# First weight piece in two loads, a mask by a product, decode value pages in mid-kernel, weight low parts on VectorE

**Trace summary.** How to read it: one execution, slowest core, us unless ns; L and a number is a source line. 1 busy time by engine, 2 the same in 40 slices (tenths; PEclk the granted TensorE clock), 3 DMA queues, 4 the chain that set the end, 5 groups by cost and what they waited for, 6 DMA issues and landing times.

```text
span 521.2 us, 9324 instructions; the slowest of 8 cores (515.2 to 521.2 us)
## 1 busy us (share of the span) xinstructions
PE 500.0 (96%) x4152; PEld 491.7 (94%) x4152; DVE 162.5 (31%) x342; ACT 106.7 (20%) x209; POOL 79.1 (15%) x70
## 2 busy tenths in 40 slices
PE   6999999999999999999999999499999999999995
PEld 6999999999999999899999999389999999999994
DVE  2645455255340311223022053163231101101154
ACT  1334322022242401102121233021001101000033
POOL 2313334013010100101010260850000000000000
PEclk9799999999999999999999999899999999999998
DMA  7599434815120420403018399976888888989601
GB/s 213 197 319 319 171 139 144 264 42 179 65 82 1 161 82 1 162 0 127 36 58 157 91 301 260 291 230 224 274 283 284 308 280 294 308 280 298 238 1 42
DMA packets 16925, 93.92 MB, mean 180 GB/s; under 512 B 3060, under 2 KB 4212, under 8 KB 6772
## 3 DMA queue, kind: packets, MB, share of 16 engines
q1 hardware_dynamic: 15028, 87.76, 52.0%
q0 software_dynamic: 1280, 4.20, 2.7%
q10 hardware_dynamic: 576, 1.36, 0.9%
HBM read 91.72 MB, written 1.60 MB: 179 GB/s over the span
## 4 chain that ended last, share of the span: by engine, by line
PE 84%; issue 4%; POOL 3%; DMA 2%; POOLq 2%; ACT 1%; DVE 1%; ACTq 0%; DVEq 0%
PE acc L507 47%; PE pre L477 23%; PE pre L490 9%; DMA w_sb<-w_pieces 2%; POOLq L441 2%; POOL v_page_sb L436 1%; PE pre L610 1%; POOL v_page_sb L398 1%; POOL prob_sb L429 1%; ACT w_hi_sb L825 1%; DVE w_lo_sb L1037 0%; POOL w_lo_sb L393 0%; DVE sq_sum_sb L999 0%; PE m L541 0%; POOLq L296 0%
## 5 line engine op out<-in xcount | busy, mean ns | idle before, releaser
L507 PE MATMUL acc<-place_n_sb,w_sb 128*128 128x129 f32 (+1 forms) x928 | 110.8, 280 | 4.2 <-DMA w_sb<-w_pieces 4.2
L507 PEld LDWEIGHTS acc<-place_n_sb,w_sb 128*128 128x128 f32 x928 | 108.2, 195 | 4.4 <-issue 4.4
L477 PE MATMUL pre<-w_hi_sb,x_hi_sb 128*128 128x256 f32 (+1 forms) x336 | 96.2, 286 | 0.2 <-DVE w_lo_sb L1037 0.2
L477 PE MATMUL pre<-w_lo_sb,x_hi_sb 128*128 128x256 f32 (+1 forms) x336 | 94.4, 281 | 0.0
L477 PE MATMUL pre<-w_hi_sb,x_lo_sb 128*128 128x256 f32 (+1 forms) x336 | 94.3, 281 | 0.0
L477 PEld LDWEIGHTS pre<-w_hi_sb,x_hi_sb 128*128 128x128 f32 x336 | 63.2, 188 | 1.1 <-issue 1.1
L477 PEld LDWEIGHTS pre<-w_hi_sb,x_lo_sb 128*128 128x128 f32 x336 | 63.2, 188 | 0.0
L477 PEld LDWEIGHTS pre<-w_lo_sb,x_hi_sb 128*128 128x128 f32 x336 | 63.2, 188 | 0.0
L507 PE MATMUL acc<-place_a_sb,w_late_sb 128*128 128x129 f32 x352 | 40.1, 274 | 0.0
L507 PEld LDWEIGHTS acc<-place_a_sb,w_late_sb 128*128 128x128 f32 x352 | 39.7, 191 | 0.0
L393 POOL TENSOR_TENSOR w_lo_sb<-w_sb,w_hi_sb 128x1024 fp32r<-128x1024 f32 x8 | 18.9, 2365 | 130.1 <-ACT w_hi_sb L825 130.1
(11 more groups left out here) (278 smaller groups left out, 578.5 us busy)
## 6 DMA issues: line engine op xcount, KB each, us to landing
w_sb<-w_pieces SPq DMA_DIRECT2D x49, 1024.0 KB, 6.6
w_late_sb<-w_pieces SPq DMA_DIRECT2D x29, 1024.0 KB, 6.6
place_k_sb<-x_pre SPq DMA_DIRECT2D x7, 512.0 KB, 9.8
w_sb<-w_pieces ACTq DMA_DIRECT2D x1, 1024.0 KB, 12.8
h_sb<-x_own SPq DMA_DIRECT2D x1, 524.0 KB, 6.2
k_own<-place_k_sb SPq DMA_DIRECT2D x1, 258.0 KB
v_own<-own_sv_sb SPq DMA_DIRECT2D x1, 258.0 KB
c_end<-state_sb SPq DMA_DIRECT2D x1, 258.0 KB
```

The source lines that it names most:

```text
L477: mm = nc.tensor.matmul(pre[:, n % 2, 0:c], xp[:, k, j * P:(j + 1) * P], wp[:, k, 0:c], start=(k == 0 and part == 0), stop=(k == KD - 1 an ...
L507: mm = nc.tensor.matmul(acc[:, g % ACC, b * n:(b + 1) * n], weights(p)[:, tile, :], x, start=(starts and t == 0), stop=(ends and t == len( ...
```

**Timings so far.**

| what | value |
|---|---|
| median of 3 runs (lowest, highest) | 521.55 us (521.31, 522.82) |
| the profiled execution: its time, its span on core 3 | 522.9 us, 521.2 us |
| spans of the 8 cores | 515.2 to 521.2 us |
| TensorE busy | 500.0 us (96%) |
| VectorE, ScalarE, GpSimd busy | 162.5, 106.7, 79.1 us |
| HBM traffic | 179 GB/s over the span, 294 to 319 GB/s in the busiest slices |
| TensorE's wait for the first weights (line 507) | 4.2 us |
| TensorE's wait for `prob` (line 696) | 7.2 us, once |
| TensorE's wait at the key products (line 490) | 1.2 us, once |
| TensorE's wait for a low part by VectorE (line 477) | 0.2 us |
| low part of half a piece, 128x1024: GpSimd (line 393), VectorE (line 1037) | mean 2.37, 2.47 us |
| VectorE's product of the same shape in `prob` (line 1331) | 1.23 us |

**Task.**

```python
def stick_breaking(q, k, v, bias, q_pos, k_pos):
    z = (jnp.einsum('bqhd,bkhd->bhqk', q, k).astype(jnp.float32) * (SB_HEAD_DIM ** -0.5)
         + bias.astype(jnp.float32)[None, :, None, None])
    mask = k_pos[None, :] < q_pos[:, None]
    log_keep = jnp.where(mask, jax.nn.log_sigmoid(-z), 0.0)
    later = lax.cumsum(log_keep, axis=3, reverse=True) - log_keep
    a = jnp.where(mask, jnp.exp(jax.nn.log_sigmoid(z) + later), 0.0)
    return jnp.einsum('bhqk,bkhd->bqhd', a.astype(v.dtype), v)
...
pk = cache_k[li][page_table].reshape(Bs, past_len, SB_HEADS, SB_HEAD_DIM)
pv = cache_v[li][page_table].reshape(Bs, past_len, SB_HEADS, SB_HEAD_DIM)
```

**Modification.** The first piece is loaded in two halves at the head of the SyncE queue, the input goes to the ScalarE queue, the first window of earlier tokens is loaded after piece 2 and not after piece 1, and there are 16 warm-up products. VectorE computes both halves of every low part. The mask becomes a product accumulated on the scores (minus 1e30 where the key is not earlier than the query), so that the running product is one scan and GpSimd is out of the heads. The value pages go through the two key-page buffers once these are free, are weighed and added one by one, and their column sums move from the last head to the last value piece. The freed memory gives two more late weight buffers (6). The store of `conv_tail` is issued earlier.

```diff
-LATE = 4
+LATE = 6
-WINDOW_AFTER = (1, 3, 4, 5, 6, 7, 8)
+WINDOW_AFTER = (2, 3, 4, 5, 6, 7, 8)
-WARM_UP = 28
+WARM_UP = 16
...
-                sp.dma_start(h[:, :, :], io["x_own"]).then_inc(sem("x_in"), 16)
+                for half, landed in ((0, sem("first_half")), (1, w_landed[0])):
+                    tiles = slice(half * TILES // 2, (half + 1) * TILES // 2)
+                    sp.dma_start(weights(0)[:, tiles, :], io["w_pieces"][0].rearrange("p (t n) -> p t n", t=TILES)[:, tiles, :]).then_inc(landed, 16)
...
                     if ORDER[p] == ("mk", 0):
                         sp.dma_start(c_dec[:, :, :], io["c_old"]).then_inc(sem("c_in"), 16)
+                        sp.wait_ge(acc_read, GROUP["cc", 1] + 1)
+                        sp.dma_start(io["conv_tail"], conv_in[:, :, NX - 3:NX], allow_slow_non_contiguous=True).then_inc(sem("tail_stored"), 16)
...
-                    pool.wait_ge(sem("beta_ready"), n + 1)
-                    nc.gpsimd.affine_select(out=prob[:, T - P:T], in_=prob[:, T - P:T], compare_op=ALU.is_gt, fill=0.0, base=0,
-                                            pattern=[[-1, P]], channel_multiplier=1).then_inc(sem("beta_masked"), 1)
...
+                pool.wait_ge(sem("k_used"), PAGES)
+                for j in range(2):
+                    page_in("cache_v", k_page[:, j, :], j, sem(f"v_landed{j}"))
...
+                def value_page(j):
+
+                    page = k_page[:, j % 2, :].rearrange("p (h d) -> p h d", h=H)
+                    share = z_dec[:, j, :].unsqueeze(2).to_broadcast([P, H, P])
+                    pool.wait_ge(sem(f"v_landed{j % 2}"), 16 * (j // 2 + 1))
+                    if j == 0:
+                        nc.gpsimd.tensor_tensor(v_sum.rearrange("p (h d) -> p h d", h=H), page, share, ALU.mult).then_inc(sem("v_used"), 1)
+                    else:
+                        nc.gpsimd.tensor_tensor(page, page, share, ALU.mult)
+                        pool.drain()
+                        nc.gpsimd.tensor_tensor(v_sum, v_sum, k_page[:, j % 2, :], ALU.add).then_inc(sem("v_used"), 1)
+                    pool.wait_ge(sem("v_used"), j + 1)
+                    if j + 2 < PAGES:
+                        page_in("cache_v", k_page[:, j % 2, :], j + 2, sem(f"v_landed{j % 2}"))
+
+                pool.wait_ge(sem("prob_dec"), 1)
+                pool.wait_ge(sem("tail_stored"), 16)
+                for j in range(PAGES):
+                    value_page(j)
...
+                            if p == 0:
+                                pe.wait_ge(sem("first_half") if b == 0 else w_landed[0], 16)
...
+                        pe.wait_ge(sem("v_used"), PAGES)
+                        for n in range(H):
+                            nc.tensor.matmul(m2[:, P + n:P + n + 1], v_sum[:, n * P:(n + 1) * P], ones[:, 0:1], start=True, stop=True)
...
                     for half in range(2):
-                        mm = nc.tensor.matmul(pre[:, half, :], own["sq"][:, n, 0:P], kT[:, n, half * 512:(half + 1) * 512], start=True, stop=True)
-                    mm.then_inc(sem("z_ready"), 1)
+                        nc.tensor.matmul(pre[:, half, :], own["sq"][:, n, 0:P], kT[:, n, half * 512:(half + 1) * 512], start=True, stop=(half == 0))
+                    nc.tensor.matmul(pre[:, 1, 512 - P:512], neg_from[:, :], big_ident[:, :], start=False, stop=True).then_inc(sem("z_ready"), 1)
...
+                sc.dma_start(h[:, :, :], io["x_own"]).then_inc(sem("x_in"), 16)
                 sc.dma_start(params[:, :], io["params"]).then_inc(sem("params_in"), 16)
-                sc.dma_start(weights(0), io["w_pieces"][0].rearrange("p (t n) -> p t n", t=TILES)).then_inc(w_landed[0], 16)
...
+                def split_half(n, half):
+                    rows = slice(half * KD // 2, (half + 1) * KD // 2)
+                    dve.wait_ge(sem("w_rounded"), 2 * n + half + 1)
+                    nc.vector.tensor_tensor(w_lo[:, rows, 0:2 * P], by_k(PIECE[HEAVY_PIECES[n]])[:, rows, :], w_hi[:, rows, 0:2 * P].bitcast(F32),
+                                            ALU.subtract).then_inc(sem(f"w_split{half}"), 1)
...
-                    nc.vector.tensor_tensor_scan(left[:, T - P:T][:, ::-1], keep[:, T - P:T][:, ::-1], sum_to[:, ::-1], 1.0, ALU.mult, ALU.max)
-                    dve.drain()
-                    nc.vector.tensor_tensor_scan(left[:, 0:T - P][:, ::-1], keep[:, 0:T - P][:, ::-1], zero[:, :].to_broadcast([P, T - P]),
-                                                 left[:, T - P:T - P + 1], ALU.mult, ALU.max).then_inc(sem("left_ready"), 1)
-                    dve.wait_ge(sem("beta_masked"), n + 1)
+                    nc.vector.tensor_tensor_scan(left[:, 0:T][:, ::-1], keep[:, :][:, ::-1], zero[:, :].to_broadcast([P, T]), 1.0,
+                                                 ALU.mult, ALU.max).then_inc(sem("left_ready"), 1)
+                    dve.wait_ge(sem("beta_ready"), n + 1)
```

More of the change, by code:

```diff
@@ L202, in split_layer @@
         own = {n: sb("own_" + n, [P, H, NT]) for n in ("mq", "mk", "mv", "mo", "sq", "sv")}
-        place_c, conv_in = sb("place_c", [P, H * NX]), sb("conv_in", [P, H, NX])
+        place_c, place_t = sb("place_c", [P, H * NX]), sb("place_t", [P, H * NX])
+        conv_in = place_t[:, :].rearrange("p (h t) -> p h t", h=H)
+        v_sum = place_t[:, 0:W]
         conv_x = place_c[:, :].rearrange("p (h t) -> p h t", h=H)
@@ L209, in split_layer @@
         inter = place_i[:, 0:H * V1].rearrange("p (h d) -> p h d", h=H)
+        big_ident = late_big
         neg_bsb = sb("neg_bsb", [P, H])
@@ L261, in split_layer @@
         prob_T = sb("prob_T", [P, KD, P])
-        v_page = sb("v_page", [P, PAGES, W])
         u = sb("u", [P, KF, NT])
@@ L322, in _ @@
                         load_window(WINDOW_AFTER.index(p))
-                    if p == 1:
+                    if p == 2:
                         sp.dma_start(w_if[:, :, :], io["w_if"]).then_inc(sem("w_if_in"), 16)
@@ L336, in _ @@
                         sp.dma_start(io["v_own"], own["sv"][:, :, :]).then_inc(sem("stored"), 16)
-                        sp.dma_start(io["conv_tail"], conv_in[:, :, NX - 3:NX], allow_slow_non_contiguous=True).then_inc(sem("stored"), 16)
                         sp.dma_start(io["conv_old"], par("conv_state")).then_inc(sem("stored"), 16)
@@ L350, in _ @@
                     sp.dma_start(io["y_own"][:, rows, :], y[:, rows, :]).then_inc(sem("stored"), 16)
-                sp.wait_ge(sem("stored"), 16 * 13)
+                sp.wait_ge(sem("tail_stored"), 16)
+                sp.wait_ge(sem("stored"), 16 * 12)
             @block.gpsimd
@@ L386, in split_block @@
                     nc.gpsimd.tensor_tensor(x_lo[:, :, at], x_raw[:, j % X_RING], x_hi[:, :, at].bitcast(F32), ALU.subtract).then_inc(sem("x_split"), 1)
[L388 to L394, removed]
                 def page_in(cache, place, j, landed):
@@ L404, in key_page @@
                     page_in("cache_k", k_page[:, j % 2, :], j, sem(f"k_landed{j % 2}"))
-                split_block(0)
-                split_weights(0)
-                for j in range(1, NPRE):
+                for j in range(NPRE):
                     split_block(j)
@@ L412, in _ @@
                                         ALU.subtract).then_inc(sem("own_split"), 1)
-                split_weights(1)
                 pool.wait_ge(sem("rows_ready"), 1)
-                for j in range(5):
+                for j in range(PAGES):
                     key_page(j)
[L417 to L427, removed]
-                    pool.wait_ge(sem("beta_ready"), n + 1)
-                    nc.gpsimd.affine_select(out=prob[:, T - P:T], in_=prob[:, T - P:T], compare_op=ALU.is_gt, fill=0.0, base=0,
-                                            pattern=[[-1, P]], channel_multiplier=1).then_inc(sem("beta_masked"), 1)
[L431 to L443, removed]
@@ new lines, in _ @@
+                pool.wait_ge(sem("k_used"), PAGES)
+                for j in range(2):
+                    page_in("cache_v", k_page[:, j, :], j, sem(f"v_landed{j}"))
+                pool.wait_ge(sem("expo_args"), 1)
+                nc.gpsimd.memset(big_ident[:, :], 0.0)
+                pool.drain()
+                nc.gpsimd.affine_select(out=big_ident[:, :], in_=big_ident[:, :], compare_op=ALU.not_equal, fill=BIG,
+                                        base=0, pattern=[[-1, P]], channel_multiplier=1).then_inc(sem("mask_ready"), 1)
@@ L496, in piece @@
                     p = PIECE[kind, i]
-                    pe.wait_ge(w_landed[slot_of(p)], 16 * LOADS[p])
+                    if p:
+                        pe.wait_ge(w_landed[slot_of(p)], 16 * LOADS[p])
                     g = GROUP[kind, i]
@@ L684, in scores @@
                         pe.wait_ge(pre_read, WINDOWS)
+                        pe.wait_ge(sem("mask_ready"), 1)
                     for half in range(2):
-                        mm = nc.tensor.matmul(pre[:, half, :], own["sq"][:, n, 0:P], kT[:, n, half * 512:(half + 1) * 512], start=True, stop=True)
```

(17 more changed lines are left out.)

**Forecast.** The prediction took TensorE to bound the kernel, so only its waits and slow stretches could be won. It summed 521.5 - 9.7 + 0.9 - 1.4 - 0.5 = 510.8 us and forecast 511.0 us, range 508.5 to 514.5.

**After the run.** Change in run time: -1.7%.

The changed kernel takes 513.13 us (median of 9 runs, 512.52 at the lowest) against 522.29 us (10 runs) for the kernel before. The ratio is 0.9828, 95% interval 0.9816 to 0.984, so about 9 us were won.

The account below looks back on a forecast made before the run.

Parts of the forecast that it names:

- The wait in the heads: Heads: TensorE waits 7.17 us for prob behind GpSimd's page weighing; moving mask and pages out wins 9.7 us, mask products cost 0.9.
- The low parts: Heavy weights' low parts: two halves on VectorE alone ready about 1.2 us sooner, removing waits of 1.2 and 0.2 us: 1.4 won.
- The start: Kernel start: first matmul moves earlier, but first window and fourth piece hold back the heavy products; 0.5 us won.
- the first matmul can move from 14.2 to about 8.5 us: Kernel start: claimed new time of TensorE's first matmul, 8.5 us against 14.2 before.
- the fourth piece wait some 4 us: Kernel start: TensorE's fourth piece waits for VectorE's first accumulator read; heavy products near 29.6 us, or 32 if the clock lowers.
- the rival of the prediction: Mid-kernel: 15 GpSimd page operations hold up VectorE, all reaching TensorE, and the start loses 3 us: about 528 us; slower 0.03.

**Why the prediction was right in its direction and range, and 2 us too low.**

The forecast was 511.0 us with a range of 508.5 to 514.5; measured were 513.13 us against 522.29 us before, a ratio of 0.9828 (0.9816 to 0.984).

**The main cause.** The gain comes from the heads: taking GpSimd's work on the decode token's value pages out of them. On every core the stretch from the last value piece to the end of the heads fell to 54.6 us, from 59.7 to 64.5 us. A kernel with only two parts of the change, value pages in mid-kernel and all low parts on VectorE, has the full gain: ratio 0.9821 (0.9793 to 0.9849), and heads of 53.7 us. With the pages alone moved, the heads took 53.7 us too.

**The wait in the heads: the size was right, its cause only in part.** The prediction read the 7.2 us wait and the slow matmuls behind it as a mask that stood behind 8 us of page weighing on GpSimd, and counted 9.7 us. On the core that was slowest before, that stretch became 9.9 us shorter (the mask products add 0.9 us there and the decode sums, moved to the last value piece, take 0.9 us away). But two causes had been left out. First, GpSimd did not only weigh, it waited: the pages were loaded beside the late weight pieces and landed after 11.0 to 14.4 us, at 318 us on one core and 327 us on another, against 3.5 us in mid-kernel. The two cores with the latest pages (324.9 and 326.6 us) had the longest heads (63.6 and 64.5 us), and the differences of 4.8 us among cores are gone with the pages. The Trainium skill says on its page "DMA: Bandwidth & Descriptors", section "Queues, rings and completion order", that each transfer engine takes turns between the queues it has work for. The 14.4 us beside a queue full of weights, against 3.5 us, agree. Second, the page work also slows VectorE. With the mask alone taken to TensorE, a running product of 2.29 us took 5.50 us beside GpSimd's additions, TensorE waited 3.1 us elsewhere, and the heads shortened by 1 us only (61.6 to 60.6, means of eight and of seven cores). So the mask product was neither sufficient nor needed; it costs 0.9 us, as counted. No run kept the page work in the heads with the pages there early, so how much of the gain belongs to the late landing and how much to the work itself stays open.

**The low parts: right.** The prediction took VectorE's 2.5 us for a half as 1.2 us of work and a stop beside GpSimd, and counted 1.4 us. With the low parts on VectorE alone and nothing else changed both halves take 2.35 us, and the ratio was 0.9964 (0.9945 to 0.9984), which is 0.8 to 2.9 us. The 1.2 us wait at the second key piece went, to 0.08 us. The Trainium skill's page "GPSIMD Engine Reference", section "Specifications", says that GpSimd's paths to SBUF are shared with VectorE and contended by VectorE instructions that read two SBUF inputs or run in a two-port mode. The trace agrees: a product over 64 columns took 2.27 us beside GpSimd and 0.23 us alone. What the prediction did not see is that this part is worth more than its 1.4 us, because it clears GpSimd's queue. With the pages moved but half of the low parts still on GpSimd, TensorE waited 5.9 to 6.9 us for a low part behind the pages, and the ratio was 0.9975. Another order of pages and low parts on GpSimd was not tried.

**The start: two steps missed, and the sum near by luck.** The first step that failed is that the first matmul can move from 14.2 to about 8.5 us. It came at 12.1 to 13.4 us. I had taken over the input's landing at 7 us from the trace before, where it was at the head of the queue. On the ScalarE queue, beside 3.5 MB ordered on the other queue, it landed at 9.0 to 10.2 us and the parameters behind it at 10.8 to 12.1. The second follows from it. The prediction let the fourth piece wait some 4 us for VectorE's read of the first accumulator. In the changed kernel it waited for that read on no core: the first window landed at about 18 us (forecast 19.5) and the read came some 6.2 us later, nearly as forecast, but TensorE, which began late, got there only after it. So the 29.6 us forecast for the heavy products and the 29.61 us measured (median of the cores; 30.75 before) agree by luck: the one was a wait for the read, the other is four pieces in a row behind a late first matmul. On the core that was slowest before it was 2.1 us that was won there, where 0.5 us was counted.

The read does bind as soon as TensorE comes sooner. With the input put first, the first matmul came at 8.4 to 9.2 us on four cores; they waited 4.1 to 5.3 us for the read, ran the fourth piece slowly, and started the heavy products at 30.0 to 32.0 us. With the new start alone, GpSimd's half of the low part delays the read, the fourth piece waited 0.4 to 2.2 us for it, the heavy products started at 31.16 us (median), and there was no gain, ratio 0.9988 (0.9975 to 1.0002).

**The missing 2 us.** The sum began at 521.5 us; with more runs the kernel before has 522.1 us, which is 0.5 us of the gap. The sum won 10.7 us, the gain between the medians is 9.0 us. It was added up along the core that was slowest before. The slowest core is another one afterwards: the last operation among all cores moved from 518.0 to 507.1 us, that is 10.9 us, near the sum. Then the end took longer: from the last operation to the end of the span 3.3 to 4.8 us, before 2.8 to 3.4, so that the longest span fell by 10.3 us only. The cores now finish within 2.3 us of each other, before within 5.8, so their last stores may collide. The traces of the experiments fit: where the cores finished within 2.5 to 3.3 us, the longest end took 4.9 to 5.9 us, and where they finished within 5.3 to 6.7 us, 3.7 to 4.4 us. No run tested the cause. The rest is the profiled execution itself, which took 522.9 us before, 0.8 us over the median, and 512.85 us after, 0.25 us under it. And the rival of the prediction, page work in mid-kernel that holds VectorE up until TensorE waits, did not come: no such wait is on the list after.

**What to carry to other kernels.**

An in-order helper engine should not carry work that waits for a transfer in front of work that the critical engine waits for; look at when its operands land, not only at how long it works. Moving such work pays only where the engine is free: here, in the order that I chose, the pages in mid-kernel paid only because the low parts had left GpSimd; each of the two alone won 0.25% to 0.36% where both won 1.8%. And before a first load is brought forward, follow what the second and third consumer wait for; here the first matmul could come up to 4.5 us sooner for nothing.

**What the runs showed of the hardware that was not expected.**

- The queue beside a load could count for more than its size: the same input of 524 KB landed 4.3 to 6.7 us after its issue at the head of the weight queue (the changed kernel with the input first) and 8.1 to 9.3 us after it on the other queue (the changed kernel), where the 44 KB of parameters behind it took 9.5 to 10.7 us; a page of the value cache took 14.4 us beside weight loads on the slowest core and 3.5 us in a stretch with fewer of them.
- VectorE stood still beside GpSimd for nearly the whole of GpSimd's operation: a product over 64 columns, 0.23 us alone, took 2.27 us beside one of 2.35 us. Reads of accumulators beside the page work kept their 0.43 us.
- With the input first, four cores waited 4.1 to 5.3 us before their fourth piece and ran it in 5.45 to 6.36 us; their mean granted clock from 24.5 to 30 us was 0.69, on one 0.50, so partly or wholly at 1.2 GHz. The four others waited 1.2 to 2.2 us and ran it in 3.81 us at 1.00 (2.4 GHz). The longer wait cost the slow piece on top of itself, as the 7.2 us wait in the heads had done.
